# Reciprocals of the softmax sums moved from ScalarE to VectorE by block transposes, with other landing times in the planned orders

## The edit

For all units of a layer but the last two, the copy of the sums out of the bank becomes a transpose in blocks of 32x32, so that column 0 of each block holds 32 sums; two reciprocals of 64x16 elements follow on VectorE (rr), and one transpose of 128x512 (rt), which reads the 16 columns broadcast 32-fold, turns them back. GpSimd then waits for that transpose. In the scheduler the landings of the first two S5 parameter sets go from 0 to 14 and 16 us, and that of the gated output from 12 to 23 us after its last piece. The bank evictions of the query tile dq1 in the input projection go from ScalarE to VectorE.

```diff
--- before.py
+++ after.py
@@ -190,6 +190,10 @@
     return first, (same[-1] if same else None), (before[-1] if before else None)
 
 
+
+ON_ACT = (len(UNITS) - 2, len(UNITS) - 1)
+
+
 def attention_work(ada):
 
     work = {}
@@ -203,9 +207,14 @@
             pre += [("un", u - 2)] + ([("dif", u - 2)] if UNITS[u - 2][2][0] == "d" and UNITS[u - 2][2][2] == 1 else [])
         put(("ce", u), "dve", 1.4, pre, 0)
         put(("co", u), "dve", 1.4, [("ce", u)], 0)
-        put(("ral", u), "act", 0.66, [("co", u)], 1)
-        put(("rae", u), "act", 0.64, [("ral", u)], 1)
-        end = [("rae", u)]
+        if u in ON_ACT:
+            put(("ral", u), "act", 0.66, [("co", u)], 1)
+            put(("rae", u), "act", 0.64, [("ral", u)], 1)
+            end = [("rae", u)]
+        else:
+            put(("rr", u), "dve", 0.45, [("co", u)], 1)
+            put(("rt", u), "dve", 0.7, [("rr", u)], 1)
+            end = [("rt", u)]
         if dst[0] == "m":
             put(("un", u), "pool", 1.45, end, 1)
             continue
@@ -268,7 +277,7 @@
 def attention_orders(ada):
 
     work = attention_work(ada)
-    ended = {("prm", 0): 0.0, ("prm", 1): 0.0, ("tile", 0): 2.0, ("tile", 1): 3.0}
+    ended = {("prm", 0): 14.0, ("prm", 1): 16.0, ("tile", 0): 2.0, ("tile", 1): 3.0}
     left = {e: [x for x in work if work[x][0] == e] for e in ("pe", "act", "dve", "pool")}
     order = {e: [] for e in left}
     free = dict.fromkeys(left, 0.0)
@@ -286,7 +295,7 @@
         if x[0] == "prm":
             return max(end_of(("y", x[1] - 2, 1)), end_of(("HT", x[1] - 2, 1)), end_of(("yg", x[1] - 3)) if x[1] > 2 else 0.0) + 8.0
         if x[0] == "ygT":
-            return end_of(("yg", 7)) + 12.0
+            return end_of(("yg", 7)) + 23.0
         if x[0] == "tile":
             return end_of(("adai", x[1])) + 6.0
         return never
@@ -508,6 +517,7 @@
     Db = [f32v(Xr, 38912, 512), Ur[:, 2048:3072].bitcast(F32)]
     Ob = [f32v(Xr, 40960, 512), f32v(Xr, 45056, 512)]
     O1[0] = f32v(Xr, 43008, 512)
+    r16 = [f32v(Xr, 48640 + 64 * i, 16) for i in range(2)]
     dsq = Nr[:, 1792:2048].bitcast(BF16)
 
 
@@ -1053,6 +1063,10 @@
     EVS = ("EVKR", "EVN20", "EVN31", "EVR", "EVK20", "EVK31", "EVV01", "EVV23", "EV")
     QUERIES = ("cq", "gq0", "gq1", "dq0", "dq1")
     ON_DVE = ("EVR", "EVKR", "EVV01", "EVV23")
+
+    def ev_on_dve(stage, t):
+        return stage in ON_DVE or (stage == "EV" and t == "dq1")
+
     SECS = ("ONES", "COMB", "KCOMB", "UQR", "UQ20", "UQ31", "UCOMB", "UK20", "UK31", "UV01", "UV23")
     BANK = {}
     for s in ORDER:
@@ -1079,8 +1093,8 @@
     RAT, TAT, ZAT, WAT = [{v: k for k, v in t.items()} for t in (RNO, TNO, ZNO, WNO)]
     LASTSEC = [s for s in ORDER if s[0] in SECS][-1]
     LASTM = [s for s in ORDER if s[0] == "M"][-1]
-    LASTV = [s for s in ORDER if s[0] in ("N", "CAST", "T", "T0", "UT") + ON_DVE][-1]
-    LASTA = [s for s in ORDER if s[0] in ("SQ", "RAW", "R") or (s[0] in EVS and s[0] not in ON_DVE and not (s[1] == "gk" and s[2] == 2))][-1]
+    LASTV = [s for s in ORDER if s[0] in ("N", "CAST", "T", "T0", "UT") or ev_on_dve(s[0], s[1])][-1]
+    LASTA = [s for s in ORDER if s[0] in ("SQ", "RAW", "R") or (s[0] in EVS and not ev_on_dve(s[0], s[1]) and not (s[1] == "gk" and s[2] == 2))][-1]
 
     def VOUT(l):
 
@@ -1144,7 +1158,7 @@
         return (pe_sec, (l, "COMB", t, g)) if g < 2 else (pe_in, (l, "M", t, g))
 
     def ev_key(l, stage, t, g):
-        return (v_in if stage in ON_DVE else a_in, (l, stage, t, g))
+        return (v_in if ev_on_dve(stage, t) else a_in, (l, stage, t, g))
 
     def pe_early(l, g, parts="uv"):
         for w in sPE.new(h_done("n1", l, g), (d_wu, (l, 2))):
@@ -1199,7 +1213,7 @@
         if t in ("ckv", "gk", "gq0", "gq1"):
             return [(v_in, (l, "N", t, g))]
         out = [(a_in, (l, "RAW", t, g))] if t[0:2] == "dk" else []
-        return out + ([(v_in, (l, "T0", t, g))] if g < 2 else [(a_in, (l, "EV", t, g))])
+        return out + ([(v_in, (l, "T0", t, g))] if g < 2 else [ev_key(l, "EV", t, g)])
 
     def sec_done(l, st, t, g):
         if st == "ONES":
@@ -1299,7 +1313,7 @@
                 for w in sACT.new((a_in, (l, "LN", t, g))):
                     act.wait_ge(*w)
                 act.activation(out=ri[n % 2], in_=ri[n % 2], func=AF.Exp, scale=-0.5).then_inc(*a_in.mark((l, "R", t, g)))
-            elif st in EVS and st not in ON_DVE:
+            elif st in EVS and not ev_on_dve(st, t):
                 for w in sACT.new(ev_from(l, st, t, g), *(VOUT(l) if st in ("EVK20", "EVK31") else []),
                                   *([(g_sb, (l, "zero"))] if t in QUERIES else [])):
                     act.wait_ge(*w)
@@ -1379,7 +1393,7 @@
                 for w in sDVE.new((v_in, (l, "N", t, g))):
                     dve.wait_ge(*w)
                 products(st, t, g, zi[ZNO[t, g] % 2], 2, 3)
-            elif st in EVS and st in ON_DVE:
+            elif st in EVS and ev_on_dve(st, t):
                 for w in sDVE.new(ev_from(l, st, t, g), *(VOUT(l) if st == "EVKR" else []),
                                   *([(g_sb, (l, "zero"))] if t in QUERIES else [])):
                     dve.wait_ge(*w)
@@ -1613,8 +1627,26 @@
                 dve.wait_ge(*w)
             b = bank(obank(u, i))
             here, there = slice(64 * i, 64 * i + 64), slice(64 - 64 * i, 128 - 64 * i)
-            dve.tensor_copy(Db[u % 2][here, :], b[there, :])
+            if u in ON_ACT:
+                dve.tensor_copy(Db[u % 2][here, :], b[there, :])
+            else:
+
+                dve.transpose(out=Db[u % 2][there, :], in_=b[there, :])
             dve.tensor_copy(Ob[u % 2][here, :], b[here, :]).then_inc(*v_un.mark((l, u, i)))
+        elif op[0] == "rr":
+
+            u = op[1]
+            for w in sDVE.new((v_un, (l, u, 1)), *([(v_un, (l, "rt", u - 2))] if u >= 2 else [])):
+                dve.wait_ge(*w)
+            for i in range(2):
+                here, there = slice(64 * i, 64 * i + 64), slice(64 - 64 * i, 128 - 64 * i)
+                dve.reciprocal(r16[u % 2][here, :], Db[u % 2][there, 0:512:32]).then_inc(*v_un.mark((l, "rr", u, i)))
+        elif op[0] == "rt":
+
+            u = op[1]
+            for w in sDVE.new((v_un, (l, "rr", u, 1))):
+                dve.wait_ge(*w)
+            dve.transpose(out=Db[u % 2], in_=r16[u % 2].unsqueeze(2).to_broadcast([128, 16, 32])).then_inc(*v_un.mark((l, "rt", u)))
         elif op[0] == "dif":
             u = op[1]
             for w in sDVE.new((g_un, (l, u)), (g_un, (l, pair_of(u)[0]))):
@@ -1708,7 +1740,7 @@
             u = op[1]
             g, _, dst = UNITS[u]
             same = pair_of(u)[1] if dst[0] == "d" and dst[2] == 0 else None
-            for w in sPOOL.new((a_ax, (l, "rae", u)),
+            for w in sPOOL.new((a_ax, (l, "rae", u)) if u in ON_ACT else (v_un, (l, "rt", u)),
                                *([(v_un, (l, "dout", same))] if same is not None else [])):
                 pool.wait_ge(*w)
             pool.tensor_tensor(out=unit_out(u), in0=Ob[u % 2], in1=Db[u % 2], op=MUL).then_inc(*g_un.mark((l, u)))
```

## The computation

```python
def attend(q, k, v, scale):
    ...
    def block(qblk):
        s = jnp.einsum('bqhgd,bkhd->bhgqk', qblk, kf)
        p = jax.nn.softmax(s, axis=-1)
        return jnp.einsum('bhgqk,bkhd->bqhgd', p, vf)
    ...

def token_mixers(h, p, lam_init, ctx, angs):
    ...
    o_diff = diff_attention(dq, dk, dv, p, lam_init)
    o_gqa = attend(gq, gk, gv, GQA_HEAD_DIM ** -0.5).reshape(b, t, -1)
    o_ssm, hT_re, hT_im = ssm_mixer(u, h0_re, h0_im, p)
    o_mla = attend(mq, mk, mv, (MLA_NOPE + MLA_ROPE) ** -0.5).reshape(b, t, -1)
    mixed = jnp.concatenate([o_diff, o_gqa, o_ssm, o_mla], axis=-1).astype(h.dtype)
    return mixed @ p['w_out'], own + (hT_re, hT_im)

def layer(x, mod, p, lam_init, ctx, angs):
    ...
    h = rmsnorm(x, p['norm1_g']) * (1.0 + sc1) + sh1
    mix, st = token_mixers(h, p, lam_init, ctx, angs)
    x = x + g1 * mix
    h = rmsnorm(x, p['norm2_g']) * (1.0 + sc2) + sh2
    x = x + g2 * sq_relu_mlp(h, p)
    return x, st
```

## Where the time went without the edit

| what | us |
|---|---|
| median of 3 runs | 1928.0 |
| lowest and highest run | 1922.13, 2075.88 |
| the profiled execution's time | 1923.84 |
| its span on the slowest core | 1922.8 |
| TensorE busy | 1582.6 (82%) |
| VectorE busy | 998.5 (52%) |
| ScalarE busy | 933.8 (49%) |
| GpSimd busy | 506.7 (26%) |

### Profiler output for the unedited kernel

One profiled execution on the slowest core, in us unless ns is written; L12 is line 12 of the kernel. 1 busy time (PEld: TensorE's weight loads), 2 busy tenths in 40 slices (PEclk: granted clock), 3 DMA queues, 4 the chain that ended last, 5 costly groups with the idle time before them and its releaser, 6 DMA issues.

```text
span 1922.8 us, 25449 instructions; the slowest of 8 cores (1907.4 to 1922.8 us)
## 1 busy us (share of the span) xinstructions
PE 1582.6 (82%) x7766; PEld 710.9 (37%) x7766; DVE 998.5 (52%) x1809; ACT 933.8 (49%) x1375; POOL 506.7 (26%) x658
## 2 busy tenths in 40 slices
PE   1667658876978999999998765887697999999995
PEld 0343224332333444444443322433322344444442
DVE  5663637883334765565336264778333374242334
ACT  3635468887884432021124556888779331202123
POOL 4255406774111002222400400577401100000000
PEclk9878789998999999999999878999999999999997
DMA  9854623446445252323431931344621512324203
GB/s 165 229 142 114 81 43 81 87 84 127 83 87 102 52 110 45 66 66 66 78 113 70 201 64 33 91 82 89 111 55 44 109 24 44 50 43 84 44 1 131
DMA packets 91107, 163.13 MB, mean 85 GB/s; under 512 B 36336, under 2 KB 55408, under 8 KB 84704
## 3 DMA queue, kind: packets, MB, share of 16 engines
q0 software_dynamic: 37616, 76.11, 25.7%
q1 hardware_dynamic: 53360, 85.40, 14.1%
HBM read 195.55 MB, written 42.01 MB: 124 GB/s over the span
## 4 chain that ended last, share of the span: by engine, by line
PE 57%; DVE 14%; issue 8%; ACT 7%; DMA 6%; POOL 5%; SPq 2%; DVEq 0%; ACTq 0%; POOLq 0%
PE pp L1906 17%; PE pp L1882 16%; PE pp L1474 5%; PE pp L1495 5%; PE pp L1860 4%; DVE Qr L807 2%; DVE Xr L1666 2%; PE pp L1221 2%; PE pp L1583 2%; DVE Xr L1617 2%; ACT Qr L1307 1%; DMA Ur<-wada 1%; DVE Xr L1605 1%; DMA Xr<-y_dr 1%; ACT Xr L1508 1%
## 5 line engine op out<-in xcount | busy, mean ns | idle before, releaser
L1508 ACT ACTIVATE Xr<-pp 128x1024 bf16<-128x1024 f32 x416 | 414.6, 1024 | 108.3 <-PE pp L1474 103.4
L1882 PE MATMUL pp<-Hr,Vr 128*128 128x512 bf16 x1536 | 338.2, 380 | 0.0
L1906 PE MATMUL pp<-Kr,Vr 128*128 128x512 bf16 x1536 | 337.6, 381 | 0.0
L1892 ACT ACTIVATE Vr<-pp 128x512 bf16<-128x512 f32 x192 | 114.3, 597 | 442.7 <-PE pp L1882 427.1
L1474 PE MATMUL pp<-Qr,Kr 128*128 128x512 bf16 (+1 forms) x896 | 252.6, 370 | 43.9 <-ACT Xr L1508 28.5
L1495 PE MATMUL pp<-Xr,Vr 128*128 128x512 bf16 (+1 forms) x896 | 258.0, 369 | 36.6 <-DVE Xr L1617 36.2
L1915 DVE SCALAR_TENSOR_TENSOR Xr<-pp,mod_sb,Xr 128x512 f32<-128x512 f32 x192 | 143.1, 750 | 159.4 <-PE pp L1906 158.4
L1906 PEld LDWEIGHTS pp<-Kr,Vr 128*128 128x128 bf16 x1536 | 150.7, 98 | 182.1 <-issue 4.1
L1882 PEld LDWEIGHTS pp<-Hr,Vr 128*128 128x128 bf16 x1536 | 150.2, 98 | 180.4 <-issue 2.4
L1898 DVE TENSOR_TENSOR Kr<-Vr 128x512 bf16<-128x512 bf16 x192 | 89.3, 473 | 194.0 <-ACT Vr L1892 193.9
L1221 PE MATMUL pp<-Hr,Xr 128*128 128x512 bf16 x480 | 133.7, 432 | 24.1 <-DVE Xr L1347 11.3
(11 more groups left out here) (209 smaller groups left out, 1994.8 us busy)
## 6 DMA issues: line engine op xcount, KB each, us to landing
Vr<-w POOLq DMA_DIRECT2D x32, 1024.0 KB, 10.7
Ur<-wada POOLq DMA_DIRECT2D x80, 256.0 KB, 4.0
Xr<-xT SPq DMA_DIRECT2D x6, 2048.0 KB, 16.0
Xr<-prm_dr SPq DMA_DIRECT2D x16, 512.0 KB, 4.4
Xr<-tab_dr SPq DMA_DIRECT2D x16, 384.0 KB, 5.4
xpark<-Xr SPq DMA_DIRECT2D x3, 2048.0 KB, 6.4
Xr<-xpark SPq DMA_DIRECT2D x3, 2048.0 KB, 17.5
yT<-Xr SPq DMA_DIRECT2D x3, 2048.0 KB, 6.5
```

Source lines behind the costliest of these rows:

```text
L1508: act.activation(out=pT[i % 3], in_=PP[i % 2][:, :], func=AF.Exp, scale=UNITS[u][1]["sc"]).then_inc(*a_ex.mark((l, i)))
L1882: ins = pe.matmul(bank(b), lhsT=W1V[n % 4][:, c, m0:m0 + 128], rhs=Ht[:, c, g * 512:(g + 1) * 512], start=(c == 0), stop=(c == 7))
L1892: act.activation(out=rl[n % 4], in_=bank(PBANK["w1", l, q, g, j]), func=AF.Relu).then_inc(*a_rl.mark((l, q, g, j)))
L1906: ins = pe.matmul(bank(b), lhsT=W2V[2 + j // 4][:, j % 4, f * 128:(f + 1) * 128], rhs=aT[:, j, g * 512:(g + 1) * 512], start=(j == 0), sto ...
```

## Expected

In the attention stages no one engine alone was taken to set the pace: ScalarE and TensorE pass score banks to and fro. The sum 22 - 3 + 35 + 2 = 56 us gave 1872 us, range 1840 to 1908 us.

## On the chip

Run time stayed within half a per cent, down by 0.43%.

The kernel with the change takes 1917.46 us (median of 21 runs) against 1927.12 us (median of 21 runs): ratio 0.9957, 95% interval 0.9945 to 0.9969, about 8 us faster. Forecast were 1872 us and a range of 1840 to 1908 us. The profiled execution has a span of 1912.5 us on core 3, the slowest; the mean of the eight cores' spans fell from 1918.1 to 1904.1 us.

The account below looks back on a forecast made before the run.

Parts of the forecast that it names:

- The step that failed most: Attention stages: later landings let scores and values fill TensorE's waits for S5 inputs and gated output, gaining 35 of 38.3 us.
- The second step: Attention stages: ScalarE loses 88 logarithm and exponential instructions, 55.4 us, two fifths of it on the path, gaining 22 us.
- The third term, VectorE: Attention stages: reciprocals and transpose add 1.1 us a unit, 48 us in all, to VectorE, taking back 3 us.
- The feared slower transpose: S5 half: a transpose taking twice a copy adds 72 us in all, time about 1963 us; chance of slower 0.04.
- The casts of the last query tile: Input projection: moving the last query tile's casts from ScalarE to VectorE gives perhaps 2 us.

## Review

### Why the prediction was wrong

It forecast 1872 us, 56 us less than before, and the change brought 8 us. The sum was 35 us from TensorE's waits for two transfers (the S5 inputs at the start of a stage, the gated output near its end), 22 us from ScalarE, 2 us from casts, less 3 us on VectorE. The main cause of the outcome: the waits did go, and others took their place. Over both attention stages, as a mean of the cores, TensorE's waits for the transfers went from 34.6 to 0 us and those for the exponentials from 29.8 to 13.5 us, together 50.9 us. In return its waits behind modulation tiles, small side matmuls for the next stages, rose by 19.6 us (from 14.9 to 34.5 us: 18.2 us for their weights, the rest for VectorE's copy of a tile out of the bank that all side work shares). Those for VectorE's copies out of the value banks rose by 11.4 us, those for casts by 2.7 us, the other waits by 0.6 us, and its own work by 2.9 us. That leaves 50.9 - 37.2 = 13.7 us of the stages in these two executions, of which some 5 us lies in the choice of executions (the one before was a long one). The prediction had 3 us for what comes back.

The step that failed most: with later planned landings "scores and values fill that time; I count 35 of the 38.3 us". That the two waits end was right. That their time is then gained was not: with the new landing times and the casts alone, and the reciprocals left on ScalarE, the kernel took 0.9998 (0.9976 to 1.0021) of the time before, though no wait for the transfers was left. All engines take their instructions in one fixed order, and new landing times make a new order. In that order 19.9 us came back behind the modulation tiles, 11.5 us as waits for the copies out of the value banks and 8.0 us in TensorE's own part. The tiles had been ranked last among TensorE's side work, and with all of them ranked first in the changed kernel these waits fell by 18.9 us, to 15.6 us, and the kernel took 0.9859 (0.9830 to 0.9888), about 19 us less than the changed kernel, give or take 6. That the two numbers match is no proof, as the rank moved other side work too. Why the copies come later by 11.5 us, with no reciprocal on VectorE, and TensorE's own part grows is not settled.

The part that was isolated is the end of layer 0. The new order put the last four of 48 modulation tiles behind the last value matmuls; one of them waited for the copy of the tile before, two for weights. The last exponential started 11.9 us ahead of the output projection instead of 2.7 us, and after this near idle stretch the eight cores ran the first 6 us of the projection at granted clocks of 0.50 to 0.77, 15 to 22 matmuls where 30 fit at 1.00. With only the last tiles of layer 0 moved earlier, the kernel took 0.9923 (0.9899 to 0.9946), 6.5 us less than the changed kernel, give or take 5. In the profiled executions layer 0 had gained 0.8 us from the change, and layer 1, which has 32 tiles and no such end, 12.9 us. The end of layer 0 belongs to the whole change: with the reciprocals on ScalarE the same landings leave no such end, and the time was not better.

The second step: two fifths of ScalarE's 55.4 us on the path, 22 us, because ScalarE had a fifth of the stage idle. With these instructions cut to one column in the kernel before, its order unchanged and nothing put on VectorE, ScalarE was rid of 37.7 us and the kernel took 0.9993 (0.9978 to 1.0007) of the time, about 1 us less. ScalarE's idle time ahead of the exponentials rose by 33.8 us: it waited for scores. The trace of before held a bound, 28.5 us that TensorE had waited in all for exponentials; it lies above the 22 us, so it would not by itself have shown the term too large. The result holds for the order of before: with the new landings in place, the move of the reciprocals to VectorE was worth 0.41 points, about 8 us (give or take 5), and the waits for exponentials fell from 24.2 to 13.5 us. The Perfetto Trace Analysis page of the Trainium skill (Identifying the Most-Contended Engine) takes the engine with the highest occupancy to be optimized first, with TensorE judged by other measures than its matmuls' busy share. ScalarE had the highest in these stages (249.09 of 311.5 us), and in the order of before this case disagrees: 37.7 us less on it were worth about 1 us.

The third term, VectorE, was right in its size and probably too small in its price. A unit got 1.2 us of new work, forecast 1.1 us (the two reciprocals, taken at 0.4 us from no row, measured 0.5 us); with 30 of these 52.6 us cut away the kernel took 0.9921 (0.9899 to 0.9944), about 7 us less than the changed kernel, give or take 5, where 3 us were forecast for the whole. In a stretch of 50 us with S5 work VectorE went from 41.82 to 46.52 us busy. The feared slower transpose did not come: 0.708 us against 0.688 us for the copy.

The casts of the last query tile went the other way: forecast was a gain of 2 us, but TensorE waited 6.5 us for ScalarE ahead of the first scores of a stage and 7.9 us for VectorE after the move.

Neither half of the change moved the time measurably by itself (0.9988 with an interval to 1.0005 for the reciprocals and casts, 0.9998 for the landings and casts); together they brought 0.43%. So the terms do not add up one by one, as the forecast's sum took them to do.

### What to carry to other kernels

Where engines hand work to and fro in fixed orders, price a relieved engine by how long the bottleneck engine waits for it, not by its busy share. Take even that as a bound and not as the gain: here a relief gave about 1 us in the old order, where TensorE had waited 28.5 us for exponentials, and about 8 us in the new one, where it had waited 24.2 us. A wait that is removed by planning counts only when the new plan has been read to its end: look at what now stands last in the stage, and whether it waits for transfers. Keep side work with a fetch chain of its own out of the tail, because here the idle tail cost also the clock of the stage behind it, and try it early in the plan: ranking these tiles first was worth about 19 us.

### What the runs showed of the hardware

The transpose that turns the reciprocals back reads 16 columns broadcast 32-fold and writes 128x512 in 0.703 us, no longer than a plain block transpose of 64x512 out of the bank (0.708 us). A reciprocal of 64x16 takes 0.248 us. Cutting ScalarE's 128x512 operations to one column saved 37.7 us over 88 of them, 0.43 us each of 0.629 us; one column still takes 0.2 us. The output projection behind the idle tail, in which TensorE had been busy 2.50 of 12 us on core 3, started at a granted clock of 0.50 there and was at 1.00 in the next window of 6 us; on the eight cores the first window was at 0.50 to 0.77.
